# A hybrid decoder layer: the order of the mixer stage, with the weight splits, the value batches and the blocks of the output projection moved

## The chip, the cores and the metric

The kernel runs on one core of a Trainium2 chip. The metric is the device time of one execution in microseconds, as a median over runs. The profiled execution has a span (first to last instruction) and its own time, which is a little longer.

## What is computed

One step of a decoder layer for 256 prompt tokens (one sequence) and 8 sample tokens (one each for eight sequences with 1024 cached tokens). The width is 1024, the hidden width of the FFNs is 2816, everything is float32.

```python
x = x + 0.5 * swiglu(rmsnorm(x, ffn1_norm))
h = rmsnorm(x, mix_norm); u, q, k, v, q_mem = split(h @ w_in)          # 256, 512, 512, 512, 256 columns
A = pool_mixer(u)                                                      # causal means over 2, 4, 8, 16 tokens, 64x64 maps
B = moba_attention(rope(norm(q)), rope(norm(k)), v, cache_k, cache_v)  # 8 heads of 64, blocks of 256 keys, top 3 and own
C = mem_attention(norm(q_mem), mem_k, mem_v)                           # 4 heads of 64, 256 memory tokens
x = x + concat(A, B, C) @ w_out
x = x + 0.5 * swiglu(rmsnorm(x, ffn2_norm))
```

For the prompt, B is plain causal attention over 256 tokens, and its memory keys and values are computed from `mem_prompt`. For the samples, keys and values come from a paged cache of 8 pages for each sequence, and the memory keys and values from their own cache. The outputs are x for both groups, and the new keys, values, memory keys and values and pool states.

## The kernel before

The layer is written engine by engine: each of the blocks for SyncE, GpSimd, ScalarE, VectorE and TensorE is one list of instructions, executed in order, with semaphores as the only ties between them. The 264 tokens (8 samples, 256 prompt) are the columns of most matmuls.

Every weight is used as a sum of two float32r parts. A unit of weights is 128x1024. SyncE loads it into one of the four slots of `raw`; ScalarE copies it into `w_hi` (`split` in its block, L666, written `W` in the order below); VectorE forms `w_lo = raw - w_hi` (`split`, L965, written `WL`), and TensorE then runs three matmuls for each tile, `three` (L1442). A slot of `raw` is free for the next load once `w_lo` is formed (and, in the projection, once the samples' matmuls have read it), and a slot of `w_hi` once TensorE's unit three places earlier is done (`w_used`). The units are numbered along the whole kernel: FFN 1, memory projection, FFN 1 out, 16 of `w_in` (from U_WIN), 8 of `w_out` (from U_MIX), then FFN 2.

The stage between the FFNs is one list, `steps()`, that all engines but SyncE walk through, each taking the entries that concern it. It has 16 rounds, one for each unit of `w_in`. A round has four parts (`P`: three matmuls of 512 columns, `project`), for two groups of 128 tokens and two row blocks. `EXTRA[r]` says which other entries stand ahead of part 0, 1, 2 and 3 and which (key 4) behind part 3 of round r. At the end of round r comes `("W", r + 4)`, unless that entry is placed somewhere in `EXTRA` or `TAIL`. `TAIL` follows the rounds. The order within the list is the order of execution on each engine.

The entries that matter here: `K b` are the logits of the samples' keys of sequence b, after VectorE has transposed their pages (`G`); `OWN`, `A 0` to `A 5` are the samples' softmax (A 0 and A 2 statistics on VectorE, A 1 a matmul that shares them over partitions, A 3 the exponentials on ScalarE, A 4 TensorE's turn and ScalarE's copy to `p_cols`, A 5 the own token); `ET 2n` and `ET 2n+1` are ScalarE's evacuations of the two projection banks after column block n (TensorE's round 4(n+1) waits for them), `ES` that of the samples' bank, `S r` the samples' matmuls; `V b` are the samples' probabilities times values; `HA`, `HM`, `HE`, `HV`, `HB`, `HT`, `PV` are the prompt's attention: logits (TensorE), maximum (VectorE), exponential (ScalarE), scaling by the inverse sum (VectorE), turn (TensorE), copy (ScalarE), product with the values (TensorE). `MG b` turns the memory keys of sequence b in place (TensorE), and a copy of ScalarE (even b) or VectorE (odd b) must be done before MG b+1, since both use one bank; HA 5 and MK need all eight. `NQ`, `NV`, `ND`, `NS`, `NG`, `NR` are the parts of head norms and rotary. `X` copies the samples' u, `POOL` is the pool mixer.

The samples' attention output is accumulated in bank 3 (sequences 0 to 3), bank 2 (4 to 7) and bank 7 (memory attention). `YR k` (ScalarE) copies such a bank out, `Y k` (TensorE) turns it back into the same bank, and VectorE copies the needed entries into `ys`; `CAT` splits `ys` into hi and lo columns of `x_hi` and `x_lo`. `HY` (ScalarE and VectorE) does the same for the prompt's output. `MIX 0` to `MIX 3` are the first four units of `w_out`, accumulated into seven of the eight banks (`M_EARLY`) while the eighth is still in use; `MX 0` to `MX 2` add the missing bank. The last four units follow the list, then `residual` (VectorE, L982), which adds the result to x block by block and splits it for FFN 2; TensorE's first FFN 2 unit takes these blocks in turn.

SyncE issues every transfer from one list: after the key pages come projection weights and value pages alternately (`load_batch("v", b)` issues eight pages of 256 KB, `keep_pages` reads eight page numbers from SBUF into registers, L461), then `w_out`'s units and the memory keys and values.

## Time and profile before

| | us |
|---|---|
| median of 3 runs | 580.0 (579.26 to 581.25) |
| the profiled execution: its own time | 579.26 |
| its span | 577.5 |
| TensorE matmul busy / VectorE / ScalarE / GpSimd | 565.7 (98%) / 394.2 (68%) / 264.5 (46%) / 16.1 (3%) |
| 240 to 350 us: TensorE / VectorE / ScalarE busy | 106.4 / 75.4 / 58.6 of 110.0 |
| mean granted TensorE clock | 0.996 of full speed |

The page gives, for each engine, the union of its instructions' times. A matmul is listed from its start to its modelled end and overlaps with the next, so a busy TensorE may still start its matmuls a little late; a wait shows as idle time before a row, in square brackets, with what ended it. In the timelines the first column is the start in us from the first instruction, the second how long the row lasted, "x" how many like instructions are merged into it. A row of the kind "DMA to landing" gives the time from the start of the issue to the last byte's semaphore. The mixer stage lies between about 203 and 373 us: round 8 starts at 265.5, round 12 at 282.0, round 15 at 310.7, `TAIL` at 323.9, MIX 0 at 349.1.

### The profile page before, as it was taken

What the parts mean: (1) busy time and instruction counts of PE and PEld (TensorE: products, weight loads), DVE (VectorE), ACT (ScalarE), POOL (GpSimd) and SP (SyncE); (2) the same over time, 40 slices, a digit from 0 to 9 for tenths busy, and PEclk for the clock granted to TensorE, in tenths of its full rate; (3) what the DMA queues carried; (4) which work ended last, traced back from release to release, by engine and by line L of the source; (5) the groups of instructions that cost most, each with busy time, mean ns of one, the idle gap of its engine ahead of it and who ended that gap; (6) DMA issues with size and microseconds to landing.
All of it is one profiled execution on the core that took longest, in us unless ns stands there. A gap on an engine that the chain in (4) does not pass through costs nothing.

```text
span 577.5 us, 13483 instructions
## 1 busy us (share of the span) xinstructions
PE 565.7 (98%) x5104; PEld 520.8 (90%) x5104; DVE 394.2 (68%) x707; ACT 264.5 (46%) x420; POOL 16.1 (3%) x24
## 2 busy tenths in 40 slices
PE   8999999999999999999999999999999999999997
PEld 7999999999899998666676779989999999999997
DVE  4776776777688877899735574677767767764443
ACT  5834345434643336444525784574343343443331
POOL 1000000000000004000000000040000000000000
PEclk8999999999999999999999999999999999999999
DMA  8699987776667655899789985836656665575512
GB/s 226 191 267 330 254 269 223 222 240 192 219 220 258 215 180 191 282 358 382 261 283 340 320 300 169 233 103 184 175 172 175 181 181 172 175 245 182 178 67 76
DMA packets 133122, 128.41 MB, mean 222 GB/s; under 512 B 6625, under 2 KB 103992, under 8 KB 133072
## 3 DMA queue, kind: packets, MB, share of 16 engines
q1 hardware_dynamic: 132791, 127.76, 70.1%
q8 instruction: 26, 0.43, 0.3%
q14 instruction: 17, 0.13, 0.1%
q10 hardware_dynamic: 288, 0.08, 0.1%
HBM read 125.12 MB, written 2.83 MB: 222 GB/s over the span
## 4 chain that ended last, share of the span: by engine, by line
PE 68%; DVE 12%; SPq 6%; issue 5%; DMA 4%; ACT 3%; DVEq 0%; ACTq 0%
PE banks L1444 21%; PE banks L1445 21%; PE banks L1446 21%; SPq L474 3%; DVE w_lo L969 3%; DVE kv L980 2%; PE banks L1452 2%; ACT w_hi L672 2%; DMA kv<-in_cache_mem_k 2%; DMA raw<-in_w_in 1%; SPq L461 1%; PE banks L1852 1%; DMA x_rows<-in_x_prompt 1%; DVE h_tmp L1010 1%; DVE early_slot L980 1%
## 5 line engine op out<-in xcount | busy, mean ns | idle before, releaser
L969 DVE TENSOR_TENSOR w_lo<-raw,w_hi 128x1024 fp32r<-128x1024 f32 x158 | 193.4, 1230 | 110.4 <-ACT w_hi L672 108.9
L1444 PE MATMUL banks<-x_hi,w_hi 128*128 128x264 f32 x768 | 221.5, 288 | 2.5 <-DVE x_lo L987 1.3
L1445 PE MATMUL banks<-x_lo,w_hi 128*128 128x264 f32 x768 | 218.0, 284 | 0.0
L1446 PE MATMUL banks<-x_hi,w_lo 128*128 128x264 f32 x768 | 217.9, 284 | 0.0
L672 ACT ACTIVATE w_hi<-raw 128x1024 fp32r<-128x1024 f32 x158 | 161.8, 1050 | 89.2 <-PE banks L1446 69.1
L1444 PEld LDWEIGHTS banks<-x_hi,w_hi 128*128 128x128 f32 x768 | 145.0, 189 | 6.8 <-DVE x_lo L987 2.7
L1445 PEld LDWEIGHTS banks<-x_lo,w_hi 128*128 128x128 f32 x768 | 145.0, 189 | 0.0
L1446 PEld LDWEIGHTS banks<-x_hi,w_lo 128*128 128x128 f32 x768 | 144.4, 188 | 0.0
L1444 PE MATMUL banks<-h_hi,w_hi 128*128 (+1 forms) x352 | 100.2, 285 | 0.0
L1446 PE MATMUL banks<-h_hi,w_lo 128*128 (+1 forms) x352 | 100.2, 285 | 0.0
L1445 PE MATMUL banks<-h_lo,w_hi 128*128 (+1 forms) x352 | 100.0, 284 | 0.0
L697 ACT ACTIVATE sg<-sg 128x264 f32<-128x264 f32 x44 | 18.7, 425 | 140.5 <-DVE sg L1005 140.5
L1445 PEld LDWEIGHTS banks<-h_lo,w_hi 128*128 128x128 f32 x352 | 66.5, 189 | 0.0
L1444 PEld LDWEIGHTS banks<-h_hi,w_hi 128*128 128x128 f32 x352 | 66.2, 188 | 0.3 <-ACT mem_kv L834 0.3
L1446 PEld LDWEIGHTS banks<-h_hi,w_lo 128*128 128x128 f32 x352 | 66.3, 188 | 0.0
L980 DVE STREAM_TRANSPOSE kv<-kv 128x1024 f32<-128x1024 f32 x28 | 34.0, 1229 | 0.0
L1444 PE MATMUL banks<-w_hi,x_hi 128*128 128x512 f32 x64 | 28.1, 439 | 0.3 <-ACT qp L759 0.3
L1446 PE MATMUL banks<-w_hi,x_lo 128*128 128x512 f32 x64 | 25.3, 395 | 0.0
L1445 PE MATMUL banks<-w_lo,x_hi 128*128 128x512 f32 x64 | 25.2, 394 | 0.0
L1019 DVE TENSOR_TENSOR h_lo<-h_tmp,h_hi 128x264 f32 (+1 forms) x44 | 19.1, 433 | 3.6
L1015 DVE TENSOR_TENSOR h_tmp<-sg,h_tmp 128x264 f32<-128x264 f32 x44 | 19.1, 433 | 2.6 <-ACT sg L697 1.3
L1010 DVE TENSOR_TENSOR h_tmp<-banks,rstd 128x264 f32<-128x264 f32 x44 | 18.7, 426 | 0.3 <-PE banks L1446 0.3
(280 smaller groups left out, 495.7 us busy)
## 6 DMA issues: line engine op xcount, KB each, us to landing
raw<-in_ffn_w_in SPq DMA_DIRECT2D x86, 512.0 KB, 4.1
raw<-in_ffn_w_out SPq DMA_DIRECT2D x44, 512.0 KB, 3.4
kv<-in_cache_k SPq DMA_DIRECT2D x56, 256.0 KB, 4.3
kv<-in_cache_v SPq DMA_DIRECT2D x48, 256.0 KB, 6.2
raw<-in_w_in SPq DMA_DIRECT2D x12, 512.0 KB, 5.8
late_slot<-in_cache_v SPq DMA_DIRECT2D x16, 256.0 KB, 5.7
raw<-in_w_out SPq DMA_DIRECT2D x8, 512.0 KB, 5.5
raw<-in_mem_w_kv SPq DMA_DIRECT2D x4, 512.0 KB, 3.4
```

What stands on the lines that cost most here:

```text
L474: sp.dma_start(value_rows(b, t), a["cache_v"][0, ds(page, 1)].rearrange("o (b k) h d -> k (o b) (h d)", b=4)).then_inc(done, 16)
L672: act.activation(w_hi[:, n % RING, :], raw[:, n % RING, :], ACT.Copy).then_inc(hi_ready, 1)
L697: act.activation(sg[:, s, :], sg[:, s, :], ACT.Silu).then_inc(silu_ready, 1)
L969: vec.tensor_tensor(w_lo[:, n % RING, :], raw[:, n % RING, :], w_hi[:, n % RING, :].bitcast(F32), ALU.subtract).then_inc(lo_ready, 1)
L980: vec.transpose(key_pair(g), key_pair(g)).then_inc(k_turned8, 1)
L1010: vec.tensor_tensor(h_tmp[:, s, :], bank[b0 + 2 * s + 1][:, 0:N], rstd[:], ALU.mult).then_inc(gu_free, 1)
L1015: vec.tensor_tensor(h_tmp[:, s, :], sg[:, s, :], h_tmp[:, s, :], ALU.mult).then_inc(hm_ready, 1)
L1019: vec.tensor_tensor(h_lo[:, ds(c, 1), :].rearrange("p a n -> p (a n)"), h_tmp[:, s, :], h_hi[:, ds(c, 1), :].rearrange("p a n -> p (a n)") ...
L1444: pe.matmul(out, lhs[0], rhs[0], start=start, stop=False)
L1445: pe.matmul(out, lhs[0], rhs[1], start=False, stop=False)
L1446: return pe.matmul(out, lhs[1], rhs[0], start=False, stop=stop)
L1452: return pe.transpose(out, in_, ident[0:k, 0:k])
```

## The change

It changes entries of the written order and of SyncE's list, and with them which block of the mixer's input comes when. The number of matmuls, activations, vector operations and transfers stays.

```diff
--- before.py
+++ after.py
@@ -60,9 +60,9 @@
 X_BANKS = (4, 5, 6, 7, 0, 1, 2, 3)
 M_FIRST = (2, 3, 0, 1, 4, 5, 6, 7)
 M_ORDER = (4, 5, 6, 7, 0, 1, 2, 3)
-MIX_K = (0, 1, 4, 5, 6, 7, 2, 3)
+MIX_K = (0, 1, 6, 7, 4, 5, 2, 3)
 J_ORDER = (2, 3, 0, 1) * 3 + (1, 2, 3, 0)
-M_EARLY = (5, 6, 0, 1, 3, 2, 4)
+M_EARLY = (5, 6, 7, 0, 1, 3, 4)
 SQ_AFTER = (1, 3, 5)
 EARLY_KEYS, LATE_KEYS = 8, 9
 KV_SLOTS = 4
@@ -390,25 +390,25 @@
             5: {1: [("T", 0), ("NV", 3), ("ND", 3), ("G", 25)], 2: [("K", 5), ("G", 26)], 3: [("T", 1)], 4: [("G", 27), ("NS", 3), ("WL", 8)]},
             6: {0: [("NG", 3)], 1: [("G", 28)], 2: [("G", 29)], 3: [("WL", 9), ("G", 30)], 4: [("S", 8)]},
             7: {1: [("G", 31)], 2: [("K", 6)], 3: [("ET", 2)], 4: [("S", 9), ("ET", 3), ("NQ", 4), ("WL", 10), ("W", 11)]},
-            8: {0: [("OWN", 0)], 2: [("NV", 4), ("ND", 4)], 4: [("S", 10), ("K", 7), ("A", 0), ("OWN", 1)]},
-            9: {0: [("WL", 11)], 2: [("S", 11), ("ES", 2)], 3: [("A", 1), ("A", 2)], 4: [("WL", 12)]},
-            10: {0: [("A", 3)], 1: [("NS", 4), ("NG", 4)], 4: [("W", 13)]},
-            11: {2: [("A", 4)], 3: [("ET", 4)], 4: [("ET", 5), ("S", 12), ("WL", 13), ("W", 14)]},
-            12: {1: [("A", 5), ("T", 2)], 2: [("T", 3), ("W", 15)], 3: [("V", 0)], 4: [("HA", 0), ("HM", 0), ("HM", 1), ("HE", 0), ("HE", 1), ("S", 13)]},
+            8: {0: [("OWN", 0)], 2: [("NV", 4), ("ND", 4)], 3: [("K", 7)], 4: [("S", 10), ("A", 0), ("OWN", 1)]},
+            9: {0: [("WL", 11)], 1: [("A", 1)], 2: [("A", 2), ("S", 11), ("ES", 2)], 4: [("WL", 12)]},
+            10: {0: [("A", 3)], 1: [("NS", 4), ("NG", 4)]},
+            11: {2: [("A", 4)], 3: [("ET", 4)], 4: [("ET", 5), ("S", 12), ("WL", 13)]},
+            12: {1: [("A", 5), ("T", 2)], 2: [("T", 3)], 3: [("V", 0)], 4: [("HA", 0), ("HM", 0), ("HM", 1), ("HE", 0), ("HE", 1), ("S", 13)]},
             13: {0: [("V", 1), ("WL", 14)], 2: [("HV", 0), ("HV", 1)], 3: [("HB", 0), ("HT", 0), ("HB", 1), ("HT", 1)],
                  4: [("PV", 0), ("V", 2), ("HA", 1), ("HM", 2), ("HM", 3), ("HE", 2), ("HE", 3), ("S", 14)]},
             14: {0: [("WL", 15)], 2: [("HV", 2), ("HV", 3)], 3: [("V", 3), ("HB", 2), ("HT", 2), ("HB", 3), ("HT", 3)],
-                 4: [("S", 15), ("ES", 3), ("PV", 1), ("HY", 0), ("YR", 0), ("HA", 2), ("HM", 4), ("HM", 5), ("HE", 4), ("HE", 5)]},
-            15: {1: [("MG", 0), ("Y", 0), ("HV", 4), ("HV", 5)], 2: [("MG", 1), ("HB", 4), ("HT", 4), ("HB", 5), ("HT", 5)],
-                 3: [("MG", 2), ("ET", 6), ("NQ", 5), ("X", 0)],
-                 4: [("ET", 7), ("PV", 2), ("W", 16), ("HA", 3), ("HM", 6), ("HM", 7), ("HE", 6), ("HE", 7), ("NV", 5), ("MG", 3), ("V", 4), ("WL", 16)]},
+                 4: [("S", 15), ("ES", 3), ("PV", 1), ("HY", 0), ("HA", 2), ("HM", 4), ("HM", 5), ("HE", 4), ("HE", 5), ("YR", 0)]},
+            15: {0: [("X", 0), ("W", 16)], 1: [("MG", 0), ("Y", 0), ("HV", 4), ("HV", 5)], 2: [("MG", 1), ("HB", 4), ("HT", 4), ("HB", 5), ("HT", 5)],
+                 3: [("MG", 2), ("ET", 6), ("NQ", 5), ("WL", 16)],
+                 4: [("PV", 2), ("HA", 3), ("HM", 6), ("HM", 7), ("HE", 6), ("HE", 7), ("ET", 7), ("NV", 5), ("MG", 3), ("V", 4)]},
         }
-        TAIL = ([("T", 4), ("NQ", 6), ("HV", 6), ("HV", 7), ("POOL", 0), ("MG", 4), ("HB", 6), ("HT", 6), ("HB", 7), ("HT", 7), ("MG", 5), ("NV", 6), ("ND", 5),
-                 ("ND", 6), ("NS", 5), ("NS", 6), ("PV", 3), ("MG", 6), ("HA", 4), ("HM", 8), ("HM", 9), ("POOL", 1), ("HE", 8), ("HE", 9), ("MG", 7),
-                 ("QT", 1), ("V", 5), ("HV", 8), ("HV", 9), ("HA", 5), ("HM", 10), ("HM", 11), ("HY", 1), ("HB", 8), ("HT", 8),
-                 ("HB", 9), ("HT", 9), ("HE", 10), ("HE", 11), ("MK", 0), ("M", 0), ("V", 6), ("HV", 10), ("HV", 11), ("PV", 4), ("M", 1), ("W", 17),
-                 ("HB", 10), ("HB", 11), ("V", 7), ("M", 2), ("HT", 10), ("HT", 11), ("YR", 1), ("V", "mem"), ("WL", 17), ("Y", 1), ("PV", 5), ("HY", 2), ("W", 18), ("CAT", 0),
-                 ("WL", 18), ("YR", 2), ("MIX", 0), ("W", 19), ("Y", 2), ("MIX", 1), ("WL", 19), ("CAT", 1), ("MIX", 2), ("MX", 0), ("MX", 1), ("MX", 2), ("MIX", 3)])
+        TAIL = ([("T", 4), ("NQ", 6), ("HV", 6), ("HV", 7), ("POOL", 0), ("MG", 4), ("HB", 6), ("HT", 6), ("HB", 7), ("HT", 7), ("NV", 6), ("ND", 5), ("ND", 6),
+                 ("NS", 5), ("NS", 6), ("MG", 5), ("PV", 3), ("HA", 4), ("HM", 8), ("HM", 9), ("POOL", 1), ("MG", 6), ("HE", 8), ("HE", 9),
+                 ("QT", 1), ("V", 5), ("MG", 7), ("HV", 8), ("HV", 9), ("HA", 5), ("HM", 10), ("HM", 11), ("HY", 1), ("W", 17), ("HB", 8), ("HT", 8),
+                 ("HB", 9), ("HT", 9), ("HE", 10), ("HE", 11), ("MK", 0), ("M", 0), ("WL", 17), ("V", 6), ("HV", 10), ("HV", 11), ("PV", 4), ("M", 1),
+                 ("HB", 10), ("HT", 10), ("HB", 11), ("HT", 11), ("M", 2), ("W", 18), ("V", "mem"), ("YR", 1), ("PV", 5), ("HY", 2), ("WL", 18), ("V", 7), ("Y", 1),
+                 ("CAT", 0), ("W", 19), ("YR", 2), ("WL", 19), ("MIX", 0), ("MIX", 1), ("Y", 2), ("CAT", 1), ("MIX", 2), ("MX", 0), ("MX", 1), ("MX", 2), ("MIX", 3)])
 
         placed = [token for extra in EXTRA.values() for tokens in extra.values() for token in tokens if token[0] == "W"] +\
             [token for token in TAIL if token[0] == "W"]
@@ -584,9 +584,9 @@
             load_batch("v", 1)
             load_projection(13)
             keep_pages(2)
+            load_batch("v", 2)
             load_projection(14)
             load_projection(15)
-            load_batch("v", 2)
             keep_pages(3)
             load_batch("v", 3)
             load_batch("v", 4)
@@ -923,14 +923,14 @@
                     act.wait_ge(v_used, V_DONE[k])
                     if k:
                         act.wait_ge(yr_psum, k)
-                    if k < 2:
+                    if k != 1:
                         act.wait_ge(s_total, 1)
-                        act.activation(y_rows_s[:], bank[V_BANKS[k]][:, :], ACT.Copy, scale=stats[:, 64 + k:65 + k]).then_inc(yr_ready, 1)
+                        act.activation(y_rows_s[:], bank[V_BANKS[k // 2]][:, :], ACT.Copy, scale=stats[:, 64 + k // 2:65 + k // 2]).then_inc(yr_ready, 1)
                     else:
                         act.activation(y_rows_s[:], bank[QM_BANK][:, :], ACT.Copy).then_inc(yr_ready, 1)
                 elif what == "CAT":
                     act.wait_ge(ys_ready, 4 + 2 * k)
-                    c0, c1 = ((2, 6), (6, 8))[k]
+                    c0, c1 = ((6, 8), (2, 6))[k]
                     act.activation(x_hi[:, c0:c1, 0:NS], ys[:, c0:c1, :], ACT.Copy).then_inc(cat_hi, 1)
             for r in range(4, KT + 2):
                 split(U_MIX + r)
@@ -1403,10 +1403,10 @@
                     vec.wait_ge(yr_psum, k + 1)
                     for two in range(2):
                         r = slice(HD * two, HD * two + HD)
-                        if k < 2:
+                        if k != 1:
                             for b4 in range(4):
                                 first = b4 * P + 4 * two + b4
-                                some = vec.tensor_copy(ys[r, 2:6, 4 * k + b4], bank[V_BANKS[k]][r, first:first + 3 * 32 + 1:32])
+                                some = vec.tensor_copy(ys[r, 2:6, 2 * k + b4], bank[V_BANKS[k // 2]][r, first:first + 3 * 32 + 1:32])
                         else:
                             for hp in range(2):
                                 first = 32 * hp + two
@@ -1415,7 +1415,7 @@
                         some.then_inc(ys_ready, 1)
                 elif what == "CAT":
                     vec.wait_ge(cat_hi, k + 1)
-                    c0, c1 = ((2, 6), (6, 8))[k]
+                    c0, c1 = ((6, 8), (2, 6))[k]
                     vec.tensor_tensor(x_lo[:, c0:c1, 0:NS], ys[:, c0:c1, :], x_hi[:, c0:c1, 0:NS].bitcast(F32), ALU.subtract).then_inc(cat_lo, 1)
             for r in range(4, KT + 2):
                 split(U_MIX + r)
@@ -1689,18 +1689,16 @@
                     if k == 0:
                         pe.wait_ge(probT_ready, UNITS)
                         pe.wait_ge(hy_lo, 2)
+                        pe.wait_ge(ys_ready, 4)
                     for m in M_ORDER if late else M_EARLY:
-                        if k == 0 and m == V_BANKS[1]:
-                            pe.wait_ge(ys_ready, 4)
-                        elif k == 0 and m == HY_BANKS[2]:
+                        if k == 0 and m == HY_BANKS[2]:
                             pe.wait_ge(hy_lo, 3)
                         mm = three(bank[m][:, 0:N], weights((U_MIX + k) % RING, m * P, (m + 1) * P), mixed[k], k == 0, False)
                     if late:
                         mm.then_inc(w_used, 1)
                 elif what == "MX":
                     pe.wait_ge(ys_ready, 6)
-                    three(bank[QM_BANK][:, 0:N], weights((U_MIX + k) % RING, QM_BANK * P, (QM_BANK + 1) * P), mixed[k], k == 0, False)\
-                        .then_inc(w_used, 1)
+                    three(bank[2][:, 0:N], weights((U_MIX + k) % RING, 2 * P, 3 * P), mixed[k], k == 0, False).then_inc(w_used, 1)
                 elif what == "SS":
                     pe.wait_ge(sum_step, KT - 1)
                     pe.wait_ge(qkT_ready, 1)
@@ -1854,7 +1852,7 @@
                     mm.then_inc(v_used, 1)
                 elif what == "Y":
                     pe.wait_ge(yr_ready, k + 1)
-                    out = bank[V_BANKS[k] if k < 2 else QM_BANK]
+                    out = bank[V_BANKS[k // 2] if k != 1 else QM_BANK]
                     for b4 in range(4):
                         mm = turn(out[:, b4 * P:(b4 + 1) * P], y_rows_s[:, b4 * P:(b4 + 1) * P])
                     mm.then_inc(yr_psum, 1)
```

In words, part by part:

- `W 13`, `W 14` and `W 15` have no place of their own any more and fall to the ends of rounds 9, 10 and 11: W 13 ahead of A 3, W 14 ahead of A 4, ET 4 and ET 5, W 15 ahead of T 2 and T 3 on ScalarE. `W 16` goes from the end of round 15 to its start, together with `X`; `WL 16` and the splits 17 to 19 also go forward.
- `K 7` stands one part earlier, `A 1` two parts and `A 2` one part earlier.
- On SyncE the value pages of batch 2 come ahead of projection weights 14 and 15.
- `YR 0` goes behind HE 4 and HE 5, `ET 7` behind HE 6 and HE 7; NV 6, ND 5, ND 6, NS 5 and NS 6 go ahead of MG 5; MG 6 behind HA 4 and POOL 1, MG 7 behind V 5, directly ahead of HA 5; HB and HT 10 and 11 alternate; V 7 goes behind PV 5.
- The memory part of the samples' output becomes Y 1 (bank 7), the second half of the sequences Y 2 (bank 2). MIX 2 and 3 take the blocks 6 and 7 (memory attention) and the two units behind them the blocks 4 and 5. The bank that MIX 0 to 2 leave out, and MX adds, is bank 2 instead of 7; MIX 0 waits for `ys_ready` 4 ahead of its first matmul instead of ahead of bank 2's.

## Rows read from the trace of the kernel before

**Rows 1.** The page's first part: busy us (share of the span) x instructions of each engine.

```profile
PE 565.7 (98%) x5104; PEld 520.8 (90%) x5104; DVE 394.2 (68%) x707; ACT 264.5 (46%) x420; POOL 16.1 (3%) x24
```

**Rows 2.** TensorE's waits, 240 to 350 us: us in total, times, longest.

```profile
PE banks L1452 <- DVE prob_pair L1389: 1.2, 3, 0.5
PE banks L1452 <- DMA kv<-in_cache_mem_k: 1.0, 1, 1.0
PE banks L1819 <- DVE stats L1357: 0.7, 1, 0.7
```

**Rows 3.** Timeline of SyncE's issues, 268 to 303 us.

```profile
269.61 0.47 SPq L562 DMA_DIRECT2D raw<-in_w_in  x1
...
275.01 0.46 SPq L562 DMA_DIRECT2D raw<-in_w_in  x1
...
276.70 18.22 SPq L474 DMA_DIRECT2D kv<-in_cache_v  x16
...
301.18 1.47 SPq L490 DMA_DIRECT2D kv<-in_cache_mem_k  x1
```

**Rows 4.** Timeline of VectorE, rounds 8 and 9.

```profile
265.81 2.36 DVE L980 STREAM_TRANSPOSE kv<-kv 128x1024 f32<-128x1024 f32 x2
...
273.21 0.16 DVE L1318 TENSOR_REDUCE stats<-own_two 128x4 f32<-128x8 f32 x1
```

**Rows 5.** Line L562 alone, the issue at 269.61 (weights 13).

```profile
DMA to landing us min/median/max: 8.8/8.8/8.8
```

**Rows 6.** Timeline of ScalarE, 273 to 282 us.

```profile
273.62 1.28 ACT L907 ACT_TABLE_LOAD   x1
277.53 0.77 ACT L907 ACTIVATE rows_x<-rows,stats 128x256 f32<-128x256 f32 x1 [2.62 <-DVE rows L1349]
...
279.13 1.04 ACT L672 ACTIVATE w_hi<-raw 128x1024 fp32r<-128x1024 f32 x1
280.19 0.60 ACT L914 ACTIVATE p_cols<-banks 128x512 f32<-128x512 f32 x1
280.69 0.68 ACT L759 ACTIVATE vp<-banks,t_rstd 128x512 f32<-128x512 f32 x1
```

**Rows 7.** Timeline of TensorE: A 4, and the start of round 12.

```profile
279.28 0.38 PE L1811 MATMUL banks<-stats,joined 128*128 128x2 f32 x2
...
282.04 0.50 PE L1444 MATMUL banks<-w_hi,x_hi 128*128 128x512 f32 x1
```

**Rows 8.** Timeline of ScalarE at the table load for square roots.

```profile
328.77 1.28 ACT L744 ACT_TABLE_LOAD   x1
330.07 0.46 ACT L744 ACTIVATE sd_h<-var_h 64x2 f32<-64x2 f32 x2
```

**Rows 9.** Line L562 alone, the issue at 275.01 (weights 14).

```profile
DMA to landing us min/median/max: 4.7/4.7/4.7
```

**Rows 10.** Timeline of ScalarE, 309 to 315 us.

```profile
309.98 0.68 ACT L928 ACTIVATE y_rows_s<-banks,stats 128x512 f32<-128x512 f32 x1
...
313.74 0.60 ACT L693 ACTIVATE kv<-banks 128x512 f32<-128x512 f32 x1
```

**Rows 11.** Timeline of TensorE: Y 0, V 7 and the start of MIX 0.

```profile
313.16 0.60 PE L1452 MATMUL banks<-ident,y_rows_s 128*128 128x128 f32 x4
...
343.90 1.93 PE L1852 MATMUL banks<-late_slot,p_cols 128*8 128x128 f32 x64
...
349.12 0.39 PE L1444 MATMUL banks<-x_hi,w_hi 128*128 128x264 f32 x1
```

**Rows 12.** Timeline of VectorE in the tail: a key copy and WL 17.

```profile
333.83 0.68 DVE L975 COPY kv<-banks 128x512 f32<-128x512 f32 x1
...
342.48 1.22 DVE L969 TENSOR_TENSOR w_lo<-raw,w_hi 128x1024 fp32r<-128x1024 f32 x1
```

**Rows 13.** Timeline of all engines, 371.6 to 378.7 us: the residual's first and seventh block.

```profile
371.69 0.77 DVE L995 SCALAR_TENSOR_TENSOR xT<-banks,xT 128x264 f32<-128x264 f32 x2
...
378.56 0.39 PE L1444 MATMUL banks<-x_hi,w_hi 128*128 128x264 f32 x1 [0.79 <-DVE x_lo L987]
```

## The prediction

> **What bounds the kernel now.** I read the page's first part, then TensorE's waits over the mixer stage, then the issue queue and each engine's timeline there. The reader is to see a TensorE that is busy 98% of the span [rows 1] and executes the same 5104 matmuls after the change. So only its waits can move. Between 240 and 350 us they are few: 1.2 us on softmax scaling, 1.0 us on the memory-key transfer, 0.7 us on the attention sums [rows 2], 2.9 us in all. That is the most that a better order can win there. ScalarE and VectorE run in program order between fixed handoffs, and SyncE issues from about 243 to 343 us almost without a pause: after the second half of projection weights 13 (269.61) it reads eight page numbers until 274.5, issues weights 14 (second half at 275.01) and 15, and then the value pages from 276.70 [rows 3]. So the question is what each in-order engine now meets ahead of work for which TensorE waits.
>
> **Step 1: the keys and the shared sums, rounds 8 and 9.** K 7 stands one part (0.70 us) earlier and meets the last transposes of its pages, which end at 265.81 + 2.36 = 268.17; TensorE would be there at 267.8. With OWN 1 behind it, round 9 begins about 0.6 us late. A 1 stands two parts earlier, but the VectorE result it needs ends at 273.21 + 0.16 = 273.37 [rows 4], and TensorE is there at 272.3. It waits 1.1 us; round 10 begins 1.5 us late. Step 2 sets a later end, so this adds nothing to it.
>
> **Step 2: W 13 ahead of the exponentials.** Without its token at round 10, weight split 13 falls to its default place, the end of round 9, ahead of A 3 in ScalarE's queue. Its data land 8.8 us after the second issue [rows 5], at 278.4. Until then the queue stands. Split 1.04 us, to 279.5; the table load 1.28, to 280.8; the exponentials, which ran from 277.53 until the split at 279.13 took over, with their last result at 279.22, 1.7 us, to 282.5 [rows 6]. TensorE's A 4 starts at 282.55 instead of 279.28 [rows 7]: +3.3 us. Here a rule speaks against the change even more. The load takes 1.28 us, and at the next load the following activation starts at once: 328.77 + 1.28 = 330.05, and 330.07 [rows 8]. The Trainium skill (ScalarE: Activation LUTs, What ACT_TABLE_LOAD costs) adds a drain of about 1.38 us to each switch. By that rule A 4 would be at 283.9; by the rows there is no drain, and I take the rows.
>
> **Step 3: W 14 ahead of the evacuations, and weights 14 behind eight pages.** This is the largest term. Value batch 2 now comes before weights 14 and 15. Its eight pages take SyncE about 6.7 us (half of the sixteen in 18.22 us with eight page reads of 4.6 us between them: (18.22 - 4.6)/2 = 6.8) [rows 3]. So the second half of weights 14 is issued at 275.01 + 6.9 = 281.9. What it then takes I bound by the two neighbours of its own form: 4.7 us, issued after a lull [rows 9], and 8.8, behind a full queue [rows 5]. The pages of batch 2 left at a pace that the queue followed, so I take 4.7: landed at 286.6 (at the other end 290.7). In ScalarE's queue W 14 is now ahead of A 4, ET 4 and ET 5. ET 4 frees the bank that the first part of round 12 overwrites. From landing: split 1.0 us, A 4 0.5 (280.19 to 280.69), ET 4 0.68 [rows 6], so ET 4 ends at 288.85. Round 12 starts at 288.9 instead of 282.04 [rows 7]: **+6.9 us**, of which TensorE stands still 3.6 in one piece. A 5, a part later, already waited 0.7 [rows 2], and what it waits for (VectorE's p_own and the reciprocal, ready at about 283.4) is there now: net **+6.15**. The 3.3 us of step 2 are inside this, not on top. All queued behind W 14 (A 4, ET 4, ET 5, W 15, T 2, T 3) is as late; only ET 4 ends last for TensorE.
>
> **Step 4: round 15.** All times from here are those of the trace before, to which 6.15 is added. SyncE's total work ahead of the memory keys is unchanged, so they are still issued at 301.18 [rows 3] and land at 312.6; TensorE now comes later, and that wait of 1.0 us is gone. What is late next: YR 0 used to run in ScalarE's idle time before the exponentials; now it follows them, from 313.74 (where the key copy MG 0 started) for 0.68 us [rows 10]. Y 0 on TensorE starts at 314.5 instead of 313.16 [rows 11]: +1.3. Then X (two small copies, some 0.3 us each) and W 16 (1.04) stand ahead of the MG 0 copy, which starts at 316.1 and ends at 316.7. MG 1 waits for it, 1.05 us. The scaling that HB 5 waited for is hidden in that. Net +1.5 where part 2 of round 15 starts.
>
> **Step 5: the tail, up to MIX 0.** The terms, in the order of time:
> T 4: its second evacuation (ET 7, 0.7 us, the form of ET 4) moves behind HE 6 and HE 7: +0.45.
> MG 5 to MG 7: VectorE's MG 5 copy now waits behind NS 5 and NS 6, which need the square roots behind a table load (1.28) [rows 8]; MG 6 waits 0.35 for it. MG 7 moves from before V 5 to directly before HA 5, which needs its copy (0.68) [rows 12]; turn 0.65 and copy less the turn's own 0.49: 0.95. Together +1.3.
> HB 8 and HB 9: their waits of 0.46 and 0.44 mostly go, as HV 8 and HV 9 are hidden now: -0.85.
> M 1: VectorE's WL 17 (1.22 us) [rows 12] now precedes HV 10, HV 11 and M 1, which TensorE was waiting for already: +1.15.
> V mem: V 7 (1.9 us from 343.90 [rows 11]) no longer covers HT 10, HT 11 and M 2 on ScalarE (0.6 + 0.5 + 0.4): +1.05.
> Y 1: PV 5 (1.0 us) no longer covers the copies into ys; MIX 0 now waits for ys_ready 4 at its first bank: turn 0.65 and copies 0.5, less 0.35: +0.85.
> Steps 4 and 5 sum to +5.4: MIX 0 would start at 349.12 + 6.15 + 5.4. Y 2 moves behind MIX 1, still 0.36 us. MIX 2 and 3 take blocks 6 and 7, MX takes bank 2; the matmul count stays, and CAT 0 and CAT 1 lie beside matmuls: nothing. I bound steps 4 and 5 by 0 (a preceding engine has all the slack I deny it) and 7 (the one saving fails too, and HE 8 is late by a further half microsecond).
>
> **Step 6: what comes back.** The last two mixer weights are split earlier relative to MIX 0. SyncE's stores and the first FFN weights follow them, and now run about 2.6 us earlier relative to MIX 0, until the ring (W 25 needs mixer unit 5 used) limits this to 1.9. The residual chain started at 371.69 because VectorE was splitting those weights, though its first bank was ready at about 368; its seventh block reached TensorE at 378.56, with 0.79 us idle [rows 13]. The chain shifts as a whole: **-1.9** (bounds 0 and -3.5, TensorE's whole loss there: 379.4 less 373.0 less 2.9).
>
> **Sum.** +6.15 + 5.4 - 1.9 = +9.65, say +9.5. The profiled execution took 579.26 (span 577.5, and 1.8 outside it): 588.8. Its median of three is 580.0, 0.7 above the profiled one: **589.5**.
>
> **Rivals.** (a) Only the front counts: step 3 holds, and the tail's waits find slack on ScalarE and VectorE, as TensorE arrives late everywhere. For it: five of the six tail terms are under 1.4 us, worked out from order. Against it: ScalarE and VectorE are late by the same 6 us there, since they wait for TensorE's matmuls. 580.0 + 6.15 + 1 - 1.9 = 585.3. (b) Weights 14 land like weights 13, 8.8 us after issue: +4.1 more, 593.6. For it: batch 2 keeps the transfers busy; against it: 4.7 was seen after 3 us of other issues. (c) The other side: the transfers overtake the plan. If weights 14 were in by 278.5, ET 4 would keep its place and the waits of rows 2 could go: 580.0 - 2.9 = 577.1. That asks SyncE to issue before 274 what it issues at 281.9 in this order; only a much cheaper page issue (0.6 us each now) could do so. (d) The moved waits all fall within other engines' slack, since the due times of the order are loose: 580.0. Against it stands the step of 3.6 us, which needs no small term.
>
> **How the numbers follow.** Forecast 0.52 (its own range 586.5 to 592.5), (a) 0.22, (b) 0.14, (c) 0.06, (d) 0.06. For 8 in 10 I go down to 584.0 and up to 594.0. A difference of 0.3% (1.7 us) is about what this measurement can tell. Faster 0.06, same 0.06, slower 0.88.
>
> **What would show it.** After the change: ScalarE idle on the landing of weights 13 and then 14, with the table load between them behind a split; TensorE idle 3 to 4 us at a 512-column matmul near 285 to 289, released by ScalarE's vp; no wait on the memory keys; new waits on y_rows_s, on key copies, on pm_cols; the residual chain closer to the end of the mixer. It is wrong if vp is evacuated before 284, which means that the split is not ahead of it or the weights landed earlier; and the size is wrong if MIX 0 starts under 357 or over 364.

## The result: 2.5% slower, 0.7 us over the upper end of the range

| | before | after |
|---|---|---|
| median, us | 580.4 (579.26 to 581.25, 4 runs) | 594.72 (594.28 to 596.60, 4 runs) |
| profiled execution: own time / span | 579.26 / 577.5 | 596.61 / 594.8 |
| mean granted clock of the profiled execution | 0.996 | 0.983 |

The ratio is 1.0254, 95% interval 1.0225 to 1.0284: +14.3 us by the medians, where 9.5 were forecast. The first part of the page and the row of the granted clock:

```profile
PE 571.9 (96%) x5104; PEld 526.5 (89%) x5104; DVE 394.5 (66%) x707; ACT 264.3 (44%) x420; POOL 16.1 (3%) x24
...
PEclk8999999999999999999799999989999999999999
```

The work is the same as in [rows 1], and yet TensorE's busy time has grown by 6.2 us. The last row shows where to look: at slices 20 and 27 of the 40 the granted clock is lower than in their neighbours, and the same matmuls last longer there. The rest is mostly waits of TensorE; the view of them, 200 to 400 us (in total, times, longest), against those of [rows 2]:

```profile
PE banks L1444 <- ACT vp L759: 5.7, 1, 5.7
PE banks L1452 <- ACT y_rows_s L928: 2.3, 1, 2.3
PE banks L1444 <- DVE x_lo L987: 1.1, 2, 0.8
PE banks L1452 <- DVE rows_m L1371: 1.0, 1, 1.0
PE banks L1836 <- ACT pm_cols L921: 1.0, 1, 1.0
PE banks L1581 <- DVE kv L980: 0.8, 1, 0.8
PE banks L1452 <- ACT kv L693: 0.8, 1, 0.8
PE banks L1806 <- DVE stats L1318: 0.8, 1, 0.8
PE banks L1771 <- DVE kv L975: 0.8, 1, 0.8
PE banks L1444 <- DVE ys L1413: 0.7, 1, 0.7
PE banks L1452 <- ACT up L759: 0.4, 1, 0.4
PE banks L1452 <- DVE kv L975: 0.3, 1, 0.3
```

Every wait that the prediction named stands in this list (the last two are T 4 and MG 6), and the wait for the memory keys is gone. The largest is the start of round 12. It can be followed through three queues. SyncE's issues and the landing of weights 14 (answers to [rows 3] and [rows 9]):

```profile
276.10 6.17 SPq L474 DMA_DIRECT2D kv<-in_cache_v  x8
...
283.12 0.46 SPq L562 DMA_DIRECT2D raw<-in_w_in  x1
```

Line L562 alone, that issue:

```profile
DMA to landing us min/median/max: 6.1/6.1/6.1
```

ScalarE, answering to [rows 6]:

```profile
278.92 1.06 ACT L672 ACTIVATE w_hi<-raw 128x1024 fp32r<-128x1024 f32 x1 [1.29 <-DMA raw<-in_w_in]
280.00 1.28 ACT L907 ACT_TABLE_LOAD   x1
281.29 0.76 ACT L907 ACTIVATE rows_x<-rows,stats 128x256 f32<-128x256 f32 x1
...
289.28 1.06 ACT L672 ACTIVATE w_hi<-raw 128x1024 fp32r<-128x1024 f32 x1 [6.29 <-DMA raw<-in_w_in]
290.24 0.58 ACT L914 ACTIVATE p_cols<-banks 128x512 f32<-128x512 f32 x1
290.72 1.26 ACT L759 ACTIVATE vp<-banks,t_rstd 128x512 f32<-128x512 f32 x2
```

TensorE, answering to [rows 7], [rows 11] and [rows 13]:

```profile
283.04 0.38 PE L1809 MATMUL banks<-stats,joined 128*128 128x2 f32 x2
...
291.54 0.77 PE L1444 MATMUL banks<-w_hi,x_hi 128*128 128x512 f32 x1 [5.67 <-ACT vp L759]
...
325.05 0.66 PE L1452 MATMUL banks<-ident,y_rows_s 128*128 128x128 f32 x4 [2.35 <-ACT y_rows_s L928]
...
366.34 0.36 PE L1444 MATMUL banks<-x_hi,w_hi 128*128 128x264 f32 x1 [0.70 <-DVE ys L1413]
...
394.28 0.39 PE L1444 MATMUL banks<-x_hi,w_hi 128*128 128x264 f32 x1 [0.79 <-DVE x_lo L987]
```

The first split waits for weights 13; the table load and the exponentials follow it, each with no pause; ScalarE then stands 6.29 us at the split of weights 14, with `p_cols` and `vp` behind it, and TensorE starts round 12 0.13 us after the first `vp` copy ends. One number in this row was not foreseen: the first matmul of round 12 lasts 0.77 us, where that form lasted 0.50 [rows 7]. The windows of the same execution (start and end, length, busy time and instructions of TensorE, its weight loads, VectorE, ScalarE and GpSimd, then granted clock, DMA share, GB/s):

```profile
286.00:290.00 4.00, 0.00 (x0) 0.00 (x0) 0.67 (x1) 0.72 (x1) 0.00 (x0) 0.89 0.64 204
290.00:296.00 6.00, 4.46 (x15) 3.80 (x16) 0.61 (x2) 3.52 (x6) 0.00 (x0) 0.50 0.76 242
318.00:325.00 7.00, 4.70 (x46) 2.78 (x44) 2.18 (x7) 4.17 (x14) 0.00 (x0) 1.00 0.90 300
325.00:330.00 5.00, 4.15 (x19) 3.60 (x20) 3.78 (x16) 2.90 (x6) 0.00 (x0) 0.67 1.06 384
390.00:399.00 9.00, 7.83 (x48) 7.20 (x46) 6.40 (x13) 7.42 (x15) 5.72 (x7) 0.81 0.11 31
```

In 286 to 290 TensorE executes nothing, and the clock begins to fall. In 290 to 296 the grant is 0.50, the lower of the two levels (1.2 GHz instead of 2.4), while round 12 already runs. The same returns behind Y 0 (0.67 in 325 to 330) and in the first matmuls of FFN 2 (0.81 in 390 to 399).

### The profile page after: what moved, and what is told of

It reads as the page before. It is cut to its first block, busy times and chain, and to the rows that moved or that the text cites. A ratio compares the mean times of both kernels' runs of the same rounds, so it can differ in the third digit from the quotient of the medians.

```text
span 594.8 us, 13484 instructions
## 1 busy us (share of the span) xinstructions
PE 571.9 (96%) x5104; PEld 526.5 (89%) x5104; DVE 394.5 (66%) x707; ACT 264.3 (44%) x420; POOL 16.1 (3%) x24
## 4 chain that ended last, share of the span: by engine, by line
PE 79%; DVE 6%; ACT 5%; issue 4%; SPq 3%; DMA 3%; DVEq 0%; ACTq 0%
PE banks L1444 24%; PE banks L1445 23%; PE banks L1446 22%; PE banks L1452 3%; PE banks L1581 2%; ACT w_hi L672 2%; SPq L474 2%; DVE w_lo L969 2%; PE banks L1850 1%; DMA raw<-in_w_in 1%; PE banks L1553 1%; DMA x_rows<-in_x_prompt 1%; DMA raw<-in_ffn_w_in 1%; ACT prob_pair L891 1%; PE banks L1771 1%
## 5 line engine op out<-in xcount | busy, mean ns | idle before, releaser
L1444 PEld LDWEIGHTS banks<-x_hi,w_hi 128*128 128x128 f32 x768 | 146.5, 191 | 6.1 <-DVE w_lo L969 1.8
L1445 PEld LDWEIGHTS banks<-x_lo,w_hi 128*128 128x128 f32 x768 | 146.5, 191 | 0.0
L1446 PEld LDWEIGHTS banks<-x_hi,w_lo 128*128 128x128 f32 x768 | 145.9, 190 | 0.0
L1444 PEld LDWEIGHTS banks<-w_hi,x_hi 128*128 128x128 f32 x64 | 12.4, 194 | 12.2 <-issue 10.4
```

The source lines that it names most:

```text
L1444: pe.matmul(out, lhs[0], rhs[0], start=start, stop=False)
L1445: pe.matmul(out, lhs[0], rhs[1], start=False, stop=False)
L1446: return pe.matmul(out, lhs[1], rhs[0], start=False, stop=stop)
```

## Where the 17.3 us of the profiled pair went

The stages are cut at matmuls of TensorE: the start of rounds 8, 13 and 15, T 4 (its first turn of `up`), MIX 0, and the end of its last matmul. "Half clock" is the time at the lower level between 265 and 400 us. All are of the one profiled execution.

| kernel | round 8 to 13 | 15 to T 4 | T 4 to MIX 0 | MIX 0 to end | half clock |
|---|---|---|---|---|---|
| before | 28.51 | 13.13 | 25.25 | 224.59 | 0 |
| after | 37.58 | 16.23 | 28.80 | 224.77 | 13.7 |
| a1_warm | 34.56 | 17.52 | 28.81 | 222.99 | 6.8 |
| a2_sp_back | 30.50 | 16.49 | 28.80 | 225.19 | 6.8 |
| a3_splits_back | 28.88 | 14.96 | 28.81 | 223.94 | 0 |
| a4_both_back | 28.69 | 14.97 | 28.80 | 223.55 | 0 |
| c1_tail_only | 28.92 | 14.49 | 28.80 | 223.41 | 3.4 |
| c2_rounds_only | 36.03 | 15.97 | 25.25 | 224.86 | 6.8 |
| c3_warm_two | 36.10 | 15.98 | 28.80 | 223.29 | 0 |
| c4_w_earlier | 28.36 | 15.48 | 25.24 | 222.63 | 3.4 |
| d1_v7_wl17_back | 37.35 | 17.64 | 28.31 | 224.55 | 17.1 |
| d2_mg_back | 36.82 | 17.63 | 28.31 | 224.13 | 13.7 |
| d3_keys_later | 29.61 | 12.52 | 25.25 | 222.98 | 0 |
| d4_ys_first | 38.38 | 16.46 | 26.51 | 224.15 | 10.2 |

Rounds 13 to 15 last 16.73 in all of them, to 0.02. After less before: +9.07, +3.10, +3.55 and +0.18, which is 15.9. The other 1.5 us of the two spans' difference lie before round 8, in code that the change doesn't touch: already the 81st matmul starts at 17.83 us instead of 16.31. Up to there the clock was at half for 6.83 us in this execution and for 3.41 in that of before; whether that is all of it isn't shown, as d4 was as late at round 8 (266.84) with no such stretch in its trace.

One caution on the table: up to T 4 the kernels before, c1 and c4 are the same code, and yet their one wait for the memory keys was 0.97, 1.81 and 2.44 us, and 15 to T 4 took 13.13, 14.49 and 15.48. The kernel before was profiled in the shortest of the three. In this stage a difference between two single executions is known to about 2 us only. From round 8 to 13 the four kernels with the old front (these and d3) lie between 28.36 and 29.61, and the five with the changed one and no filler between 36.03 and 38.38. T 4 to MIX 0 repeats to a hundredth.

## The experiments

Theory at the start: the loss is the sum of the written order's waits, as the steps have it, and of a granted clock that falls behind the long ones. Rivals: the clock falls on its own; or only one of the front's two edits matters; or the tail's waits depend on the late front. Medians are given with the ratio to the kernel before, timed on the same chip in the same session, and its 95% interval.

**The front: the clock, SyncE's order, the splits.**

a1_warm fills the wait ahead of round 12 with matmuls of ones into a bank that is free there:

```diff
+                if r == 12 and tt == 1 and kk == 0:
+                    pe.wait_ge(qkT_ready, QK_COUNT[0])
+                    for _ in range(22):
+                        pe.matmul(bank[MISC][:, 0:P], ones[:], ones[:], start=True, stop=True)
```

> The changed kernel, with 22 matmuls of ones (128 columns, into a bank that nothing reads) in TensorE's wait ahead of round 12. The wait (5.7 us) stays as long, since ScalarE's vp ends it. Theory 'late ScalarE and, behind the wait, half the clock': the granted clock stays at 1.00 from 285 to 300 us, round 13 starts 1.5 to 2 us earlier, and the kernel takes 592.5 to 593.2 instead of 594.7. Rival 'the clock costs nothing, what it slows is absorbed by later waits': 594.7.

Measured: 592.57 (591.54 to 596.23), 1.0201 (1.0131 to 1.0272). The median is where the theory had it, but the interval of its ratio reaches over the changed kernel's 1.0254, so the time alone doesn't rule out the rival by which the clock costs nothing. The trace does: the wait is filled and the clock stays up. A row of TensorE's timeline (the 22 calls are 44 rows in the trace), and then the window 289 to 296 us:

```profile
284.06 5.18 PE L1532 MATMUL banks<-ones 128*128 128x128 f32 x44
```

```profile
289.00:296.00 7.00, 7.00 (x93) 5.38 (x91) 0.61 (x2) 2.42 (x4) 0.00 (x0) 1.00 0.87 280
```

Round 12 to 13 takes 11.0 us instead of 13.04. A stretch of half clock behind Y 0 (321.6 to 328.4) remained; from round 15 to T 4 this execution took 1.3 us more than the changed kernel's.

a2_sp_back restores SyncE's order, a3_splits_back the places of W 13 to W 15, and a4_both_back both:

```diff
# a2
-            load_batch("v", 2)
             load_projection(14)
             load_projection(15)
+            load_batch("v", 2)
# a3
-            10: {0: [("A", 3)], 1: [("NS", 4), ("NG", 4)]},
-            11: {2: [("A", 4)], 3: [("ET", 4)], 4: [("ET", 5), ("S", 12), ("WL", 13)]},
+            10: {0: [("A", 3)], 1: [("NS", 4), ("NG", 4)], 4: [("W", 13)]},
+            11: {2: [("A", 4)], 3: [("ET", 4)], 4: [("ET", 5), ("S", 12), ("WL", 13), ("W", 14)]},
# and ("W", 15) ahead of ("V", 0) in round 12
```

> The changed kernel with SyncE's order as before: weights 14 and 15 ahead of value batch 2; W 13 to W 15 stay early. Theory 'the split only hurts because its data are late': weights 14 land near 280, ScalarE does A 3 (ends at 281.5), W 14, A 4, ET 4 in one go, round 12 starts about 283.7 (before: 282.0) and the stall is under 2 us, the clock does not fall: 585 to 586.5. Rival 'the early splits alone are the cause, whenever the data land': over 591.

> The changed kernel with W 13, W 14 and W 15 at their old places; value batch 2 stays ahead of weights 14. Theory 'late weights hurt only where a split for them stands ahead of the evacuations': W 14 waits for its data until about 288 in ScalarE's slack ahead of T 2 and T 3, round 12 is not late, the kernel takes 585 to 586. Rival 'the late weights reach TensorE anyway, by T 2, T 3 or round 14': over 589.

> The changed kernel with both undone (SyncE's order and the three splits). If either undoing alone takes the front's whole cost away, this one is equal to both of the others within 1 us, 584.5 to 586: left are the keys and A 1 (about 1.5), rounds 15 and the tail (about 5.4) less the earlier residual (1.9). Rival 'two costs that add': this one is faster than either by the other's share, some 3 us or more.

Measured: a2 589.01 (588.48 to 590.56), 1.0128 (1.0067 to 1.0190); a3 585.06 (584.12 to 588.15), 1.0054 (1.0028 to 1.0081); a4 586.43 (583.65 to 587.71), 1.0085 (1.0057 to 1.0113). From round 8 to 13 the early splits alone cost 1.8 us over a4 (30.50 less 28.69), the page order alone 0.2 (28.88), and the two together 8.9 (37.58), of which 2.0 are the clock. The 0.2 is less than the 1.2 us by which this stage differs between kernels with the same front, the 1.8 not much more; the 8.9 is far outside. They do not add: ScalarE's queue blocks only if a split is early and its data late. The expectation for a2 was too low by 2.5: with the front only 2 us late, YR 0 behind HE 4 and HE 5 still made Y 0 wait 2.35 us, with a stretch at half clock behind it, which I had left out. a4 was expected within 1 us of a3 and at most at 586; its median is 1.4 over a3's and 0.4 over that end. The two intervals overlap and the stages agree to 0.4, so nothing is read from this, beyond that undoing both is not faster than undoing one. In a3 and a4 the memory keys (1.62 and 1.52) take most of that wait, and no such stretch follows.

**The rounds and the tail apart.** c1_tail_only is the changed tail, mixer order and Y/MX banks with the old `EXTRA` and SyncE list; c2_rounds_only is the reverse.

```diff
# c1, against the changed kernel (c2, against the kernel before: the same lines the other way)
-            8: {0: [("OWN", 0)], 2: [("NV", 4), ("ND", 4)], 3: [("K", 7)], 4: [("S", 10), ("A", 0), ("OWN", 1)]},
+            8: {0: [("OWN", 0)], 2: [("NV", 4), ("ND", 4)], 4: [("S", 10), ("K", 7), ("A", 0), ("OWN", 1)]},
...
-            load_batch("v", 2)
             load_projection(14)
             load_projection(15)
+            load_batch("v", 2)
```

> The changed tail, mixer order and Y/MX banks alone; the sixteen rounds and SyncE's list as before. Theory (costs by order, each part of the change on its own): from T 4 to MIX 0 TensorE needs 28.8 us instead of 25.25 (+3.5), from MIX 0 to the end 1.9 less (the residual chain starts earlier), no wait in the rounds: +1.6, between 0.3% slower and a little less. Rival (the tail's waits only arise because the front is late): no new waits, and -1.9: faster than before.

> The changed rounds 8 to 15 and SyncE's list alone; tail, mixer order and banks as before. Theory: round 12 7 to 8 us late (5.7 of wait), a stretch of half clock right behind it (+1.8), Y 0 and MG 1 late (+1.5), T 4 at +9 to +12, and no more after it, with the 1.9 us of the earlier residual missing: 9 to 12 us over before. Rival (the tail's order takes half of the loss): 6 to 7 over before.

Measured: c1 583.66 (581.59 to 584.85), 1.0037 (1.0011 to 1.0062); c2 591.86 (590.07 to 593.37), 1.0200 (1.0170 to 1.0229). TensorE's waits in c1, 265 to 325 us, and in c2, 265 to 340:

```profile
PE banks L1452 <- DMA kv<-in_cache_mem_k: 1.8, 1, 1.8
```

```profile
PE banks L1444 <- ACT vp L759: 4.0, 1, 4.0
PE banks L1452 <- ACT y_rows_s L928: 2.3, 1, 2.3
PE banks L1811 <- ACT stats L910: 1.3, 1, 1.3
```

The tail's 28.80 us stand in every kernel that has the tail as changed, whatever the front, and 25.25 in every one without it. So the rival by which its waits come from the late front is out. c1's own loss is 2.1 us by the ratio, where 1.6 was expected; c2's is 11.6, in the range of the theory. The block order of the mixer and the exchange of banks 2 and 7 were run only together with the rest of the tail.

**Both long waits filled.** c3_warm_two is a1 and, beyond it:

```diff
                 elif what == "Y":
+                    if k == 0:
+                        pe.wait_ge(s_evac, 4)
+                        for _ in range(16):
+                            pe.matmul(bank[S_BANK][:, 0:P], ones[:], ones[:], start=True, stop=True)
                     pe.wait_ge(yr_ready, k + 1)
```

> The changed kernel with matmuls of ones in both long waits of TensorE: 22 ahead of round 12 and 16 ahead of Y 0; nothing else differs. Theory (the granted clock falls because TensorE stands still): no stretch of half clock at round 12, none at round 15, 3 to 4 us less than the changed kernel, 590.5 to 592. Rival (the falls come whatever TensorE does): half clock still somewhere in rounds 12 to 15, and a time of 592.5 to 595.

Measured: 591.74 (590.96 to 592.22), 1.0187 (1.0160 to 1.0213). The windows of it that answer to those of the changed kernel:

```profile
290.00:296.00 6.00, 6.00 (x67) 4.64 (x69) 0.61 (x2) 3.21 (x5) 0.00 (x0) 1.00 0.91 295
...
325.00:330.00 5.00, 4.52 (x32) 3.14 (x34) 2.76 (x7) 2.46 (x5) 0.00 (x0) 1.00 1.07 383
390.00:399.00 9.00, 8.21 (x64) 7.88 (x64) 6.66 (x6) 6.59 (x13) 5.38 (x5) 1.00 0.25 71
```

The clock is 1.00 in all three, and the loss falls from 2.54% to 1.87%, by 3.9 us (the medians differ by 3.0, and the two intervals just don't overlap). The matmuls of ones do no work of the layer; all they give is that TensorE doesn't stand still. With them the kernel lies at 580.4 x 1.0187 = 591.3, which is 1.8 over the forecast. The third window has no filler near it: there the clock may have held for another reason, and 1.5 of the 3.2 us by which the two executions differ from round 8 on lie behind MIX 0.

**The residual chain.** c4_w_earlier is the kernel before with two splits moved:

```diff
-("HT", 11), ("YR", 1), ("V", "mem"), ("WL", 17), ("Y", 1), ("PV", 5), ("HY", 2), ("W", 18), ("CAT", 0),
-("WL", 18), ("YR", 2), ("MIX", 0), ("W", 19), ("Y", 2), ("MIX", 1), ("WL", 19), ("CAT", 1),
+("HT", 11), ("W", 18), ("YR", 1), ("W", 19), ("V", "mem"), ("WL", 17), ("WL", 18), ("WL", 19), ("Y", 1), ("PV", 5), ("HY", 2), ("CAT", 0),
+("YR", 2), ("MIX", 0), ("Y", 2), ("MIX", 1), ("CAT", 1),
```

> The kernel before, with only weight splits 18 and 19 moved forward in the tail into the idle time of ScalarE and VectorE (18 ahead of YR 1, 19 behind it, both lo parts behind WL 17). Theory (step 6: the residual chain starts 1.9 to 2.9 us earlier as the stores and FFN 2 loads follow the slots of raw): 1.5 to 2.5 us faster than before. Rival (the earlier residual in the changed kernel comes from the block order of the mixer, not from the splits): same time.

Measured: 579.00 (577.43 to 579.95), 0.9952 (0.9927 to 0.9976): 2.8 us faster than before. The first blocks of the residual, on VectorE, stand at:

```profile
371.62 0.77 DVE L995 SCALAR_TENSOR_TENSOR xT<-banks,xT 128x264 f32<-128x264 f32 x2
```

MIX 0 starts at 350.98 in this execution, so the chain begins 20.64 us after it, where it was 22.57 [rows 13]. That is the 1.9 of step 6, without the new block order. The spans of the two profiled executions don't show the gain (577.4 and 577.5), since this one waited 2.44 us for the memory keys and that one 0.97; the timed runs do.

**Single pieces of the tail.** d1_v7_wl17_back moves two entries of the changed kernel back, d4_ys_first one pair more, d2_mg_back the turns of the memory keys:

```diff
# d1
-("M", 0), ("WL", 17), ("V", 6), ... ("M", 1), ("HB", 10), ... ("M", 2), ... ("WL", 18), ("V", 7), ("Y", 1)
+("M", 0), ("V", 6), ... ("M", 1), ("WL", 17), ("HB", 10), ... ("V", 7), ("M", 2), ... ("WL", 18), ("Y", 1)
# both also raise the count of V entries that YR 1 waits for (V_DONE) from 8 to 9
# d4, beyond d1
-("PV", 5), ("HY", 2), ("WL", 18), ("Y", 1)
+("PV", 5), ("Y", 1), ("HY", 2), ("WL", 18)
# d2
-("NV", 6), ... ("NS", 6), ("MG", 5), ("PV", 3), ("HA", 4), ... ("POOL", 1), ("MG", 6), ... ("QT", 1), ("V", 5), ("MG", 7),
+("MG", 5), ("NV", 6), ... ("NS", 6), ("PV", 3), ("MG", 6), ("HA", 4), ... ("POOL", 1), ... ("MG", 7), ("QT", 1), ("V", 5),
```

> The changed kernel with V 7 ahead of M 2 again and WL 17 behind M 1 again. Theory (two terms of step 5, each by its own place): no wait at M 1 and none at V mem, so that MIX 0 comes 2.0 us earlier relative to T 4 (26.8 us instead of 28.8) and V 7 covers them; the median 2 us under the changed kernel. Rival (a wait removed there is met again at the next handoff, Y 1 or MIX 0): 28.8 stays about 28, under 1 us gained.

> The changed kernel with MG 5 to MG 7 at their old places in the tail. Theory: the waits of 0.34 at MG 6 and 0.78 at HA 5 go, MIX 0 comes 1.1 us earlier relative to T 4, less a part for waits at HB 8 and HB 9 (0.9 in the kernel before) if these belong to the place of MG 7: between 0.2 and 1.1 us gained. Rival (HB 8 and HB 9 depend on another move): 1.1 us in full.

> d1 (V 7 ahead of M 2, WL 17 behind M 1) and, beyond it, Y 1 ahead of HY 2 and WL 18. In d1 TensorE waited 2.49 us at MIX 0 for the copies into ys, which stood in VectorE's queue behind x_lo (0.69) and the split WL 18 (1.21). Theory (HY 2 and WL 18 ahead of these copies are what ends last at MIX 0 in the changed kernel, and the place of V 7 only decides at which of two waits it is cover): the wait at MIX 0 falls to 0.6 or less, T 4 to MIX 0 takes 26.4 us (28.3 in d1, 28.8 in the changed kernel). Rival (YR 1 or Y 1 is itself late): the wait stays over 1.5 us, 27.5 or more.

Measured: d1 596.27 (594.40 to 596.70), 1.0217 (1.0179 to 1.0256); d2 595.40 (593.71 to 597.70), 1.0216 (1.0170 to 1.0262); d4 594.18 (593.68 to 594.59), 1.0223 (1.0198 to 1.0249). These medians say little, since each kernel keeps the front with its varying clock; the stage of the table says more. In d1 the waits at M 1 and V mem are gone, and T 4 to MIX 0 is only 0.49 shorter. TensorE's waits, 340 to 372 us, and VectorE in d1:

```profile
PE banks L1444 <- DVE ys L1413: 2.5, 1, 2.5
```

```profile
364.25 0.69 DVE L1394 TENSOR_TENSOR x_lo<-banks,x_hi 128x512 fp32r<-128x512 f32 x1 [5.58 <-ACT x_hi L902]
364.86 1.22 DVE L969 TENSOR_TENSOR w_lo<-raw,w_hi 128x1024 fp32r<-128x1024 f32 x1
365.99 0.51 DVE L1413 COPY ys<-banks 64x8 f32<-64x8 f32 x4
```

and in d4:

```profile
364.26 0.52 DVE L1413 COPY ys<-banks 64x8 f32<-64x8 f32 x4 [5.53 <-PE banks L1452]
364.81 0.69 DVE L1394 TENSOR_TENSOR x_lo<-banks,x_hi 128x512 fp32r<-128x512 f32 x1
365.41 1.22 DVE L969 TENSOR_TENSOR w_lo<-raw,w_hi 128x1024 fp32r<-128x1024 f32 x1
```

In d1 the wait has moved: MIX 0 waits 2.49 us for the `ys` copies, which stand behind HY 2's `x_lo` and WL 18. d4 takes them ahead of both, and the stage falls to 26.51, 2.3 less than as changed, with 0.70 left at MIX 0 (26.4 and at most 0.6 were expected). So d1's rival was right for d1, and d4 shows what it ran into. In d2 the 0.34 and 0.78 went and 0.46 and 0.44 came back at HB 8 and HB 9, for the reason that the theory named; the stage is 0.49 shorter, 0.22 of it by these waits.

**A version without the key wait.** d3_keys_later is c4 and, in round 15:

```diff
-15: {1: [("MG", 0), ("Y", 0), ("HV", 4), ("HV", 5)], 2: [("MG", 1), ("HB", 4), ...], 3: [("MG", 2), ("ET", 6), ...], 4: [("ET", 7), ("PV", 2), ...
+15: {1: [("Y", 0), ("HV", 4), ("HV", 5)], 2: [("MG", 0), ("HB", 4), ...], 3: [("MG", 1), ("ET", 6), ...], 4: [("ET", 7), ("MG", 2), ("PV", 2), ...
```

> The kernel before with splits 18 and 19 moved forward as in c4, and the turns MG 0 to MG 2 of the memory keys each one place later in round 15 (Y 0 first), so that TensorE reaches MG 0 about 1.4 us later. Theory (the wait for the memory keys, 0.97 to 2.44 us in the runs so far, is what is left, and a granted clock at half follows it where it is long): wait under 1.1 us, no half clock behind it, 1 to 2.5 us less than c4, about 577. Rival (the key copies now become late for MG 1 and MG 2 and take the gain back): 579, as c4.

Measured: 576.86 (576.30 to 579.08), 0.9892 (0.9858 to 0.9926), 1.1% faster than before. In c4 the wait for the memory keys, and the clock in the window behind it:

```profile
313.66 1.12 PE L1452 MATMUL banks<-ident,kv 128*128 128x128 f32 x4 [2.44 <-DMA kv<-in_cache_mem_k]
```

```profile
313.00:317.00 4.00, 3.34 (x14) 2.97 (x15) 1.24 (x11) 0.96 (x3) 0.00 (x0) 0.57 0.89 328
```

In d3 that wait is gone from TensorE's waits between 240 and 372 us, whose largest are:

```profile
PE banks L1452 <- DVE prob_pair L1389: 1.6, 3, 0.7
PE banks L1819 <- DVE stats L1357: 0.7, 1, 0.7
```

Round 15 to T 4 takes 12.52 us, less than in any other kernel here. That d3 is faster than c4 rests on two sessions, each with its own runs of the kernel before; the intervals (0.9927 to 0.9976, 0.9858 to 0.9926) just don't overlap, and the medians differ by 2.1 us.

## Why the prediction missed

Its direction and the waits that it named were borne out, its size was not: 594.72 against 589.5, and 594.0 at the upper end. What failed first of all is the price of TensorE's standstill in step 3: it was taken as time lost once. The clock's fall behind it stands in no step and in no rival, so it was put at nothing; it cost 2.0 us at round 12, and more behind Y 0 and in the residual. The second term that failed is the landing of weights 14 in the same step: 4.7 us were taken, by [rows 9], and measured were 6.1 (5.4 to 6.1 in the eight kernels with the pages of batch 2 first that were profiled). Rival (b) had nearly the right time, 593.6, with a landing of 8.8 that did not occur.

Step by step, the profiled pair less the 1.5 us of the start. (The 2.9 us of waits from which the prediction set out leave out a fourth row of the same view, 0.3 us for `qp`; nothing hangs on it.)

- Step 1, round 10 at +1.5: +2.3 in the changed kernel, 1.5 in a4. Waits 0.84 at K 7 and 0.79 at A 1, where 0.6 and 1.1 were forecast. As forecast, it added nothing to step 2's end.
- Step 2, A 4 at 282.55: at 283.04, or 281.5 less the start. Weights 13 landed after 7.9 us, not 8.8. The exponential starts at 281.29, where the table load that began at 280.00 ends (280.00 + 1.28): no drain, as read from [rows 8]. The Trainium skill (ScalarE: Activation LUTs, What ACT_TABLE_LOAD costs) has about 1.38 us of drain there; here its load time agrees and the trace has no room for the drain, and the measurement decides.
- Step 3, issue at 281.9: 283.12, or 281.6 less the start. From landing to the start of round 12: 2.28 us, forecast 2.3. Round 12 at +8.0 instead of +6.9: 1.4 for the landing, less 0.3 for the earlier issue. The wait is 5.67 instead of 3.6, since it also begins 1.0 us earlier (step 2). From round 12 to 13 the saving at A 5 came, and more of it than the 0.7 forecast (11.0 us in a1, a4 and c3 instead of 11.97: -0.95), but +1.07 stands there in sum: 2.0 us of clock. So +9.07 at round 13 instead of +6.15.
- Step 4 with the first term of step 5 (T 4), +1.95 from round 15 to T 4: +1.84 in a3 and a4, +3.10 in the changed kernel, where the clock is at half from 326.7 to 330.1. Y 0 waited 2.35, MG 1 0.80 and T 4 0.38, and the waits of 0.97 (keys) and 0.33 (HB 5) were gone: +2.23 by the waits, so some 0.9 by the clock, as far as one pair can tell in this stage.
- Step 5, T 4 to MIX 0, +3.45 (5.4 less step 4's 1.5 and the 0.45 of T 4): +3.55. The waits are those named: 0.34 and 0.78 (forecast 0.35 and 0.95), 1.02 at M 1 (1.15), 1.01 at V mem (1.05), 0.70 at MIX 0 (0.85), and HB 8 and 9 gone. These sum to 2.95, where 3.5 was forecast for them; the remaining 0.6 of the stage stand in no listed wait, so the agreement of the sum is in part luck. The terms also can't be had back one by one, as d1 shows: undoing two terms worth 2.2 gave 0.5, as V 7 (1.93 us of TensorE) is cover for one wait or for another.
- Step 6, -1.9: the chain began 21.07 us after MIX 0 in the changed kernel (-1.5), 20.62 in a1 (-1.95) and 20.64 in c4 (-1.93), but 20.93 to 22.15 in the nine others with the splits moved; before and c2, without that, had 22.57 and 22.87. So the step is there in all twelve and its size is not fixed; what sets it isn't shown. From the residual's last wait (0.79) to the end of the last matmul, the same code took 196.8 us in the changed kernel and a2, in which the clock was at half behind that wait (394.9 to 398.4 in the changed kernel), and 195.1 to 195.6 in the twelve others. So the clock took back at least 1.3 of the 1.5.

The sum, redone: 9.65 by the steps; 1.1 for the later round 12 (landing and issue), less 0.25 at A 5; 0.3 for Y 0 and MG 1; 0.1 of step 5; 0.4 of step 6 (1.5 instead of 1.9); 0.4 in FFN 2, which takes 195.5 us in c3 and 195.15 in the kernel before, for a reason that isn't shown; and 2.0, 0.9 and 1.3 of clock at the three places, the last two rougher than the first. That is 15.9, as measured between round 8 and the end. The medians differ by 14.3 and the profiled pair by 17.3: the profiled execution lies at the upper end of the changed kernel's, with a mean clock of 0.983 where the four timed runs had 0.983 to 0.994.

The Trainium skill (TensorE: Matmul & The Clock Gate, HAM oscillation — how this bites in real kernels) describes a kernel in which each wait for a transfer is followed by matmuls at half clock, and prices that at half of the throttled time. The trace agrees here in kind: of the stretch at half clock at round 12, 4.4 us lie behind the wait, half of which is 2.2, and 2.0 were lost.

What stays open: the mean clock differs between timed runs of one kernel (0.980 to 0.991 in d1), and a stretch at half clock came at the residual's last wait (0.79) in the changed kernel and in a2, and not in the twelve others, all with that wait at 0.78 to 0.80. The filler shows that standing still brings the fall at round 12 and Y 0. It doesn't show what decides at a short wait, nor that the residual's stretch comes from the wait ahead of it.

## What to carry over

A wait of TensorE that is long in one piece can cost more than its length (here 5.67 us cost 2.0 more): price the matmuls behind it at the lower clock too, or fill it with work, if only matmuls of ones. In an in-order queue, moving a step ahead of a handoff is cheap only while its data arrive first: two moves that cost 2 us or less alone cost 8.9 together, so check the issue order and the use order as one. And before counting waits one by one, ask which work is cover for several of them; what a term is worth is seen only when the next one in the queue is moved as well.
